# A new order within the unit steps, six row buffers, and weight units loaded two at a time, in a two-block transformer kernel on one core

### Which function is being tuned?

```python
def chunk(xc):
    q = (xc @ w_pq).reshape(P_CHUNK, P_HEADS, 2, P_DK // 2)
    s = jnp.einsum('thpd,hpkd->thpk', q, sub_keys)
    ...
    expert = e1 * N_KEYS + e2
    gate = jax.nn.softmax(best.astype(jnp.float32), axis=-1).astype(xc.dtype)
    act = jax.nn.gelu(jnp.einsum('thkd,td->thk', u_tab[expert], xc), approximate=False)
    return jnp.einsum('thk,thkd->td', gate * act, v_tab[expert])
```

### Which lines change?

It has three parts.

1. **Order within a step of the merged stage.** On VectorE `dot` of step i moves to the front of the step, ahead of `split_lo`, and `gathered` of the same step's dot comes at its end. On ScalarE `pair_weight` moves from the end of the step to just behind `split_hi`.
2. **Row buffers.** `UV_RING` goes from 4 to 6, `DOT_FUSED` from 88 to 90, the GpSimd queue starts with six gathers, and the rule that places `chunk_in` among the gathers follows the new end of a row's use.
3. **Weight loads.** `raw` becomes two buffers of two units, `w_all` is laid out so that two units lie side by side in each partition's row (8192 bytes), and one DMA of 1 MB brings both. It is issued where the odd unit's load stood; the even unit's place in SyncE's program holds nothing now. The splits of both units wait for the whole pair. Three semaphores are merged into one, `tables_in`.

```diff
-DOT_FUSED = 88
+DOT_FUSED = 90
-UV_RING = 4
+UV_RING = 6
...
-        raw = [at(4 * j, f"raw{j}", [P, 8, P]) for j in range(RING)]
+        raw_two = [at(8 * x, f"raw_two{x}", [P, 2, 8, P]) for x in range(RING // 2)]
+        raw = [raw_two[j // 2][:, j % 2] for j in range(RING)]
...
         def split_hi(act, r, j):
-            act.wait_ge(landed[j], 16 * r + 16)
+            act.wait_ge(landed[j // 2], 16 * r + 16)
...
             def weights(r, j):
-                sp.wait_ge(lo_done, RING * r + j + 1 - RING)
-                sp.dma_start(raw[j][:].rearrange("p a b -> p (a b)"),
-                             w_all[r * RING + j]).then_inc(landed[j], 16)
+                if j % 2:
+                    sp.wait_ge(lo_done, RING * r + j + 1 - RING)
+                    sp.dma_start(raw_two[j // 2][:].rearrange("p c a b -> p (c a b)"),
+                                 w_all[r * (RING // 2) + j // 2]).then_inc(landed[j // 2], 16)
...
-                while q < CHUNK_ROUNDS and weigh_step(RING * (q - 1) - 1) <= DOT_STEP[n - UV_RING] + 1:
+                while q < CHUNK_ROUNDS and weigh_step(RING * (q - 1) - 1) <= DOT_STEP[n - UV_RING]:
...
             for i in range(STEPS):
                 hi_ahead(act, R_F + i // RING, i % RING)
+                if i in DOT_AT:
+                    pair_weight(DOT_AT[i])
                 if i and ORDER[i - 1][0] == "up":
                     act_up(ORDER[i - 1][1])
                 for n in WEIGH_AT.get(i, ()):
                     act_w(n)
-                if i in DOT_AT:
-                    pair_weight(DOT_AT[i])
...
             for i in range(STEPS):
+                if i in DOT_AT:
+                    dot(DOT_AT[i])
                 lo_ahead(dve, R_F + i // RING, i % RING)
...
-                if i - 1 in DOT_AT:
-                    gathered(DOT_AT[i - 1])
                 if i in DOT_AT:
-                    dot(DOT_AT[i])
+                    gathered(DOT_AT[i])
```

More of the change, by code:

```diff
@@ L265, in build @@
         Y = at(S + 46, "Y", [P, D])
-        UV = [at(kb, f"UV{j}", [P, 2 * D]) for j, kb in enumerate((112, 48, S + 50, S + 58))]
+        UV = [at(kb, f"UV{j}", [P, 2 * D]) for j, kb in enumerate((112, 48, S + 50, S + 58, S + 70, 104))]
         Z = [at(S + 4 * b, f"Z{b}", [P, D]) for b in range(NB)]
@@ L325, in build @@
         x_in, ctx_in = sem("x_in"), sem("ctx_in")
-        landed = [sem(f"landed{j}") for j in range(RING)]
+        landed = [sem(f"landed{x}") for x in range(RING // 2)]
         hi_done, lo_done, unit_done = sem("hi_done"), sem("lo_done"), sem("unit_done")
@@ L369, in build @@
         bias_mm, bias_out = sem("bias_mm"), sem("bias_out")
-        lam_in, lam_exp = sem("lam_in"), sem("lam_exp")
-        keys_in, bias_tables, relb_made = (
-            sem("keys_in"), sem("bias_tables"), sem("relb_made"))
+        lam_exp = sem("lam_exp")
+        tables_in, relb_made = sem("tables_in"), sem("relb_made")
         out_done = sem("out_done")
@@ L398, in split_hi @@
         def split_hi(act, r, j):
-            act.wait_ge(landed[j], 16 * r + 16)
+            act.wait_ge(landed[j // 2], 16 * r + 16)
             if not (isinstance(r, int) and r == 0):
                 act.wait_ge(unit_done, RING * r + j + 1 - RING)
-            nc.scalar.activation(w_hi[j][:], raw[j][:], ACT.Copy).then_inc(hi_done, 1)
+            nc.scalar.activation(w_hi[j][:], raw[j], ACT.Copy).then_inc(hi_done, 1)
         def split_lo(dve, r, j):
             dve.wait_ge(hi_done, RING * r + j + 1)
-            nc.vector.tensor_tensor(w_lo[j][:], raw[j][:], w_hi[j][:].bitcast(F32),
+            nc.vector.tensor_tensor(w_lo[j][:], raw[j], w_hi[j][:].bitcast(F32),
                                     ALU.subtract).then_inc(lo_done, 1)
@@ L701, in _ @@
                 sp.dma_start(mod_up[q][:].rearrange("p a x -> p (a x)"), w_mods[q]).then_inc(up_in[q], 16)
-            for j in range(RING):
-                sp.dma_start(raw[j][:].rearrange("p a b -> p (a b)"), w_all[j]).then_inc(landed[j], 16)
-                if j == 1:
+            for x in range(RING // 2):
+                sp.dma_start(raw_two[x][:].rearrange("p c a b -> p (c a b)"), w_all[x]).then_inc(landed[x], 16)
+                if x == 0:
                     sp.dma_start(CX[:], ctx_t).then_inc(ctx_in, 16)
@@ L814, in chunk_in @@
                 if q >= LATE:
-                    if q == LATE:
-                        for x in range(2):
-                            pool.wait_ge(act_saved[x], 32 * EARLY)
                     pool.dma_start(act_in[q % 2][:], act_dram[q - LATE]).then_inc(act_back[q % 2], 16)
@@ L826, in _ @@
             chunk_in(1)
-            gather(3)
+            for n in range(3, 5):
+                gather(n)
+            for x in range(2):
+                pool.wait_ge(act_saved[x], 32 * EARLY)
+            gather(5)
             q = 2
-            for n in range(4, NS):
-                while q < CHUNK_ROUNDS and weigh_step(RING * (q - 1) - 1) <= DOT_STEP[n - UV_RING] + 1:
+            for n in range(UV_RING, NS):
+                while q < CHUNK_ROUNDS and weigh_step(RING * (q - 1) - 1) <= DOT_STEP[n - UV_RING]:
                     chunk_in(q)
@@ L1258, in _ @@
             swish(6)
-            act.dma_start(SK[:], sub_keys).then_inc(keys_in, 16)
+            act.dma_start(SK[:], sub_keys).then_inc(tables_in, 16)
             act.dma_start(crow1[:], bass.AP(c_rows.tensor, D, [[0, P], [1, D]])).then_inc(crow_in, 16)
@@ L1401, in _ @@
                        lambda k: MOD2[:, k:k + 1], hi=rhk)
-            act.dma_start(hotz[:], bias_hot).then_inc(bias_tables, 16)
-            act.dma_start(relb[0:BUCKETS, :], rel_bias).then_inc(bias_tables, 16)
+            act.dma_start(hotz[:], bias_hot).then_inc(tables_in, 16)
+            act.dma_start(relb[0:BUCKETS, :], rel_bias).then_inc(tables_in, 16)
             for n in range(8):
@@ L1437, in _ @@
             act_post(act, tl, 0, 1, 7, 5)
-            act.dma_start(lb_sb[:], bass.AP(b_lambda.tensor, 0, [[0, P], [1, 256]])).then_inc(lam_in, 16)
+            act.dma_start(lb_sb[:], bass.AP(b_lambda.tensor, 0, [[0, P], [1, 256]])).then_inc(tables_in, 16)
             act.wait_ge(lam_exp, 1)
@@ L2220, in _ @@
             dve_post(dve, tl, 0, 1, 0, 5)
-            dve.wait_ge(lam_in, 16)
+            dve.wait_ge(tables_in, 64)
             for x in range(2):
@@ L2659, in scores_of @@
                 if g == 0:
-                    pe.wait_ge(keys_in, 16)
+                    pe.wait_ge(tables_in, 16)
                 pe.wait_ge(q_ready, g + 1)
@@ L2789, in _ @@
             pe_sums(pe, tl, 2, T)
-            pe.wait_ge(bias_tables, 32)
+            pe.wait_ge(tables_in, 48)
             pe.wait_ge(relb_made, 1)
@@ L2914 @@
     assert w_all.shape[0] == RING * (ROUNDS + 1), w_all.shape
+    w_all = w_all.reshape(-1, 2, P, 8 * P).transpose(0, 2, 1, 3).reshape(-1, P, 16 * P)
     w_mods = a["w_mod"][0][:, 0:MOD_UP * P].reshape(4, 2, P, MOD_UP * P).transpose(0, 2, 1, 3).reshape(4, P, 2 * MOD_UP * P)
```

### What does the profiler show before the change?

How to read it: one execution, slowest core, us unless ns; L and a number is a source line. 1 busy time by engine, 2 the same in 40 slices (tenths; PEclk the granted TensorE clock), 3 DMA queues, 4 the chain that set the end, 5 groups by cost and what they waited for, 6 DMA issues and landing times.

```text
span 3490.7 us, 44837 instructions
## 1 busy us (share of the span) xinstructions
PE 3191.2 (91%) x15685; PEld 2585.4 (74%) x15685; DVE 2470.1 (71%) x4554; ACT 1428.9 (41%) x2461; POOL 264.4 (8%) x237
## 2 busy tenths in 40 slices
PE   7998989899889998898889998788999989889998
PEld 4775557698889987777767776556888866578886
DVE  5998985789979767777777776775756666564344
ACT  5336654343334433333333334464423246533232
POOL 0000000000000122222222210000000000000000
PEclk9999999999999999999999999899999989999999
DMA  5242224533457788888888874721466522113222
GB/s 232 99 136 67 91 76 154 199 110 118 148 159 219 224 306 299 299 306 305 312 321 329 336 281 154 143 68 67 137 195 192 186 70 85 49 63 106 97 97 78
DMA packets 150569, 603.33 MB, mean 173 GB/s; under 512 B 16077, under 2 KB 25421, under 8 KB 133103
## 3 DMA queue, kind: packets, MB, share of 16 engines
q1 hardware_dynamic: 98208, 363.13, 30.2%
q0 software_dynamic: 34528, 207.11, 17.2%
q10 hardware_dynamic: 17646, 30.64, 3.4%
HBM read 549.95 MB, written 50.86 MB: 172 GB/s over the span
## 4 chain that ended last, share of the span: by engine, by line
PE 45%; DVE 31%; ACT 9%; issue 8%; DVEq 3%; DMA 2%; ACTq 0%; PEld 0%; PEldq 0%; SPq 0%; POOL 0%; POOLq 0%
PE ps L425 12%; PE ps L427 12%; PE ps L426 12%; ACT w_hi L403 6%; DVE w_lo L408 4%; DVE UV L2122 4%; DVE Y L2131 3%; DMA mod_in<-w_modr 2%; DVE WL L2113 2%; DVE wf L2106 2%; DVE mod_in L1450 2%; DVE nmax L1956 1%; DVE f_sb L1891 1%; PE ps L2748 1%; DVE A L2082 1%
## 5 line engine op out<-in xcount | busy, mean ns | idle before, releaser
L408 DVE TENSOR_TENSOR w_lo<-raw,w_hi 128x1024 fp32r<-128x1024 f32 x535 | 655.3, 1225 | 475.8 <-ACT w_hi L403 470.4
L425 PE MATMUL ps<-RH,w_hi 128*128 128x512 f32 (+1 forms) x2464 | 926.3, 376 | 62.6 <-DVE RL L530 39.3
L426 PE MATMUL ps<-RL,w_hi 128*128 128x512 f32 (+1 forms) x2464 | 911.6, 370 | 0.0
L427 PE MATMUL ps<-RH,w_lo 128*128 128x512 f32 (+1 forms) x2464 | 911.4, 370 | 0.0
L403 ACT ACTIVATE w_hi<-raw 128x1024 fp32r<-128x1024 f32 x535 | 562.6, 1052 | 411.4 <-PE ps L427 342.2
L425 PEld LDWEIGHTS ps<-RH,w_hi 128*128 128x128 f32 x2464 | 468.2, 190 | 145.3 <-issue 68.9
L426 PEld LDWEIGHTS ps<-RL,w_hi 128*128 128x128 f32 x2464 | 467.9, 190 | 59.7 <-issue 2.2
L427 PEld LDWEIGHTS ps<-RH,w_lo 128*128 128x128 f32 x2464 | 467.4, 190 | 58.7
L2711 PE MATMUL ps<-w_hi,WH 128*128 128x512 f32 x768 | 316.3, 412 | 77.6 <-DVE WL L2113 74.9
L2712 PE MATMUL ps<-w_lo,WH 128*128 128x512 f32 x768 | 306.4, 399 | 0.0
L2713 PE MATMUL ps<-w_hi,WL 128*128 128x512 f32 x768 | 306.0, 398 | 0.0
(11 more groups left out here) (389 smaller groups left out, 4209.5 us busy)
## 6 DMA issues: line engine op xcount, KB each, us to landing
raw<-w_all SPq DMA_DIRECT2D x536, 512.0 KB
mod_in<-w_modr SPq DMA_DIRECT2D x128, 512.0 KB, 4.3
peer_gate_scratch<-Gs POOLq DMA_DIRECT2D x12, 2048.0 KB, 12.1
GL<-peer_gate_scratch POOLq DMA_DIRECT2D x32, 768.0 KB, 6.2
act_scratch<-act_out ACTq DMA_DIRECT2D x72, 192.0 KB, 2.3
act_in<-act_scratch POOLq DMA_DIRECT2D x18, 768.0 KB, 8.1
mod_up<-w_mods SPq DMA_DIRECT2D x4, 2048.0 KB, 18.8
Tb<-bias_row_scratch POOLq DMA_DIRECT2D x32, 256.0 KB, 3.1
```

Source lines behind the costliest of these rows:

```text
L408: nc.vector.tensor_tensor(w_lo[j][:], raw[j][:], w_hi[j][:].bitcast(F32), ALU.subtract).then_inc(lo_done, 1)
L425: nc.tensor.matmul(out_ap, w_hi[slot][:, k, :], rh, start=start and x == 0, stop=False)
L426: nc.tensor.matmul(out_ap, w_hi[slot][:, k, :], rl, start=False, stop=False)
L427: last = nc.tensor.matmul(out_ap, w_lo[slot][:, k, :], rh, start=False, stop=stop and x == n - 1)
```

### How long did it take before?

| | |
|---|---|
| three runs | 3491.92, 3492.07 and 3486.51 us, median 3491.92 |
| the profiled execution | 3492.39 us, its span 3490.7 us |
| granted TensorE clock, mean | 0.968 of full speed |
| busy: PE, DVE, ACT, POOL | 3191.2, 2470.1, 1428.9, 264.4 us |
| weight loads, 536 of 512 KB | 363.13 MB on SyncE's queue with the modulation rows and the rest |
| GpSimd's queue (gathers, gates) | 207.11 MB |

### Faster or slower?

The kernel now needs 2.2% less time.

| | median, us | lowest to highest | ratio to the kernel before, 95% interval |
|---|---|---|---|
| before | 3490.74 | 3486.51 to 3492.07 | |
| the change | 3413.88 | 3411.91 to 3415.83 | 0.9782 [0.9765, 0.9799] |

The change makes the kernel 2.2% faster, 76.9 us. The forecast was 3439, 25 us above the measured time. The profiled execution of the changed kernel took 3415.83 us, its span is 3414.1 us, its mean granted clock 0.965 of full speed.

The account below looks back on a forecast made before the run. The prediction took the VectorE-ScalarE loop to bound the merged stage. From 3492.4 us it took 93 (order) and added 37 (PW and OUT) and 3 (elsewhere): 3439, range 3425 to 3455 (0.55), wide range 3400 to 3477.

Parts of the forecast that it names:

- What bounds the merged stage: Merged stage: the loop between VectorE and ScalarE's copy w_hi bounds it, 874.5 of 876.5 us, not either engine's work.
- TensorE's own time, 763 us: Merged stage: 56 up and 128 down units take 763 us if only TensorE counts.
- VectorE has 119 us to spare: Merged stage: VectorE's 644 us of work leave 119 us under TensorE's 763, so TensorE becomes the bound.
- Its gain, 113 less 20 kept: Merged stage: the new order gains 93 us, from 113 above TensorE's time less 20 for late copies and clock.
- Buffers at 0: Merged stage: two more row buffers remove no wait for gathers and only cover the faster pace, 0 us.
- Larger loads worth 0: Whole run: loads of two units gain 0, since readers of raw waited only 6.1 us for loads.
- PW and OUT, +37: PW and OUT: pairs issued behind modulation rows land late, 13 + 27 us less 2.6, costing 37 us.
- 0 if something else covers it: PW and OUT: the low side of the late pairs' cost, 0 us; the high side was 45.
- PQ, UP and the attention, +3: PQ, UP and attention after the merged stage: pair delays mostly covered, 3 us added (0 to 12).
- Rival (A): Merged stage gains, PW and OUT cost nothing because TensorE's three prepared units cover the copies: 3402 us, chance 0.15.
- Rival (B): Merged stage gives half, through late pairs or two dots in a row: 3475 us; chance 0.2 including what lies towards the forecast.
- Rival (C): Merged stage: late pairs hold ScalarE's copy and VectorE, 221 us at a 10.8 us landing; slower, 3521 us, chance 0.1.

Follow-up runs that it names:

- e2: The kernel before with the new order within a step alone (four row buffers, 88 dots in the loop part, single loads): 3379.25 us.
- e5: The kernel before with the new order, six row buffers and 90 dots, single loads (the change without its part 3): 3374.27 us.
- e6: The kernel before with the new order and three row buffers instead of four, single loads: 3376.69 us.
- e7: The kernel before with the new order and two row buffers instead of four, single loads: 3483.08 us.
- e1: The changed kernel with the pair of units issued at the even unit's place in PW and OUT, ahead of the modulation rows: 3375.81 us.

### Why was the prediction right, point by point?

- **What bounds the merged stage: right.** The 230.6 us of waits for `w_hi` came from the copy standing behind the dot's pair: e2 changes only the order, and the stage falls from 876.5 to 759.8 us.
- **TensorE's own time, 763 us: right.** It measured 760.0, 3 us less. Beside it the prediction says that matmuls run at 1.2 GHz for a while after each longer wait. The trace of before shows it for some: behind the 2.6 us wait that ended at 1460.5 the granted clock stayed 1.00, behind an equal one that ended at 1508.8 it was 0.50 from 1510.2.
- **VectorE has 119 us to spare: right.** It waits 116.8 us for copies now, and TensorE waits for `WL` 0.5.
- **Its gain, 113 less 20 kept: the mis-sized term.** The prediction kept 20 us for the single part, where `WL` has a margin of 1.3 us, and for the clock after a wait. Measured: 0.5 us of waits for `WL` and a clock of 1.00. The gain is 116, not 93, and these 23 us (20 kept, 3 of TensorE's own time) are nearly all of the 25 between forecast and median. The 20 us came from no row. The margin of 1.3 us was read as a risk; yet nothing in the single part delays a copy by as much: of the 16 waits for pairs, 20.5 us in all, eleven fall in the loop part, where `WL` has two units of lead, and the five in the single part are at most 1.0 us. All together reach TensorE with 0.5 us.
- **Buffers at 0: right** (e5 against e2), and with them that four cover the gathers: three cost 3.4 us of the stage (e6), two the gain (e7).
- **Larger loads worth 0: right.** e1 and e5 have the same ratio within their intervals.
- **PW and OUT, +37: right in mechanism and sum.** Seven waits, of 3.8 to 8.6 us, 40.0 in all; the stretch is 37.7 us longer. In PW they are 3.8, 4.0 and 4.0 us (4.3 forecast), in OUT 7.0, 8.6, 6.0 and 6.7 (6.8 forecast). From issue to landing the forecast was 7.6 us (648.99 to 656.6); the two pairs shown took 7.9 and 9.5, and all four of OUT lie between 6.9 and 9.5. OUT came out a little dearer than its 27 us (28.3) and PW cheaper than its 13 (11.8), which cancels. Of the prediction's two sides, "0 if something else covers it" is refuted.
- **PQ, UP and the attention, +3: right in size, but not shown to come from the loads.** Between OUT and the merged stage (720 to 1300 us) ScalarE's copies wait 63.6 us for pairs, 65.3 in e1, hidden as the prediction said: at the end of UP the kernel is where it was behind OUT (35.8 both times). Behind the merged stage it loses 4 us (-80.6 to -76.6), but e2 and e5, with single loads, lose 6 there and e1, with pairs, nothing.
- **Rival (A)** is refuted by the marks of PW and OUT. **Rival (B)** by the stage's 760 us. **Rival (C)** priced a stage in which the pairs land at 10.5 us or more, and said that nothing happens up to 8.4. The median landing in the stage is 7.7 us; 37 of the 92 pairs take over 8.4 and four over 10.5, and ScalarE waits for 16 of them, 2.4 us at most. Those waits fit into the time by which VectorE is ahead of TensorE, so a late pair costs VectorE's spare time first, which the rival left out. Its ground was real, a DMA share of 0.94, but its price never fell due. The 6.9 us that the prediction calls the time of 1 MB alone was not that: from 575.0 to 581.6 us the DMA engines moved 283 GB/s, nearly twice that load's bytes, and the pairs take 5.2 us by the median of the run.

The best kernels are e1, e5, e6 and e2, 3374 to 3379 us, all faster than both the kernel before and the change. Their intervals overlap; what they share is the order, and that in PW and OUT no load is issued behind rows that it needn't stand behind.

### What carries over to other kernels?

An engine that executes in order makes everything behind a waiting instruction wait too: when engine A idles on B and B on A, look which instruction stands in front of the one that is waited for, and put it behind. Joining two loads into one DMA moves one of them to another place in its queue's program; ask what stands in front of it there before asking what bandwidth it brings, and expect nothing from it where the loads are hidden. When a bound goes, compute the next engine's own time from marks in the timeline: here it came within 3 us, and what was kept back from it without a row was the forecast's error.

### What did the runs show of the hardware?

- The core's DMA engines moved 363 GB/s over 467 us of the merged stage with a DMA share of 0.94 (and 354 GB/s over 760 us in e2). The Trainium skill (DMA: Bandwidth & Descriptors, Specifications) gives about 358 GB/s of HBM per core; the loop part is a little above that, and the 425 GB/s of the earlier trace rows well above it. The measurement decides: it is no hard limit at this length.
- A load's landing depends on what is in flight with it about as much as on its size: 1 MB takes 5.2 us by the median of the run, 7.7 beside the gathers of the merged stage, and 7.9 and 9.5 behind modulation rows in OUT; a row of 512 KB takes 3.5 by the median of the run.
- TensorE held its full clock, 1.00 (2.4 GHz), for 760 us with 0.5 us of waits; with 74.9 us of waits for `WL` in 876.5 it was granted 0.97 and 0.99, and in PW and OUT 0.94 with 14.9 us of idle time in 133.9 and 0.84 with 46.0 in 171.6.
